# Buffers of the second block laid out anew: 21 places for expert chunks, another order of their first loads, the second norm's rows loaded last

**Profiler page.** One profiled execution on the slowest core, in us unless ns is written; L12 is line 12 of the kernel. 1 busy time (PEld: TensorE's weight loads), 2 busy tenths in 40 slices (PEclk: granted clock), 3 DMA queues, 4 the chain that ended last, 5 costly groups with the idle time before them and its releaser, 6 DMA issues.

```text
span 1793.8 us, 26178 instructions
## 1 busy us (share of the span) xinstructions
PE 1637.8 (91%) x10696; PEld 1288.2 (72%) x10696; DVE 1084.7 (60%) x1540; ACT 745.7 (42%) x974; POOL 0.2 (0%) x4
## 2 busy tenths in 40 slices
PE   7999999999999999999999899868779989997776
PEld 6877799998877798998887676435368767653433
DVE  6966767877886768877587662221265965412124
ACT  4666444554546535454456541101044564211111
POOL 0000000000000000000000000000000000000000
PEclk9999999999999999999999999989889999899888
DMA  7543346554563445555643499999945427899996
GB/s 257 181 150 135 129 165 203 172 199 148 180 194 102 160 134 188 187 179 153 208 154 122 164 406 381 417 416 414 401 146 181 165 94 289 351 413 416 413 416 240
DMA packets 174272, 422.55 MB, mean 236 GB/s; under 512 B 15984, under 2 KB 68568, under 8 KB 157528
## 3 DMA queue, kind: packets, MB, share of 16 engines
q1 hardware_dynamic: 174168, 421.07, 64.3%
HBM read 419.99 MB, written 1.05 MB: 235 GB/s over the span
## 4 chain that ended last, share of the span: by engine, by line
PE 63%; DMA 15%; DVE 12%; SPq 4%; ACT 3%; issue 3%; DVEq 0%; ACTq 0%
PE lot L287 16%; PE lot L289 16%; PE lot L288 16%; DVE w_lo L257 4%; PE lot L2248 4%; DMA e_hi<-w_exp_up 3%; SPq L2145 3%; DMA two_e_gates<-w_exp_down 3%; DMA raw<-w_exp_up 2%; ACT w_hi L252 2%; DMA two_e_sqT<-w_exp_up 1%; DMA two_e_gates<-w_exp_up 1%; DMA e_lo<-w_exp_up 1%; PE lot L414 1%; DMA e_hi<-w_exp_down 1%
## 5 line engine op out<-in xcount | busy, mean ns | idle before, releaser
L257 DVE TENSOR_TENSOR w_lo<-raw,w_hi 128x2048 fp32r<-128x2048 f32 (+4 forms) x194 | 431.8, 2230 | 129.0 <-ACT w_hi L252 128.3
L252 ACT ACTIVATE w_hi<-raw 128x2048 fp32r<-128x2048 f32 (+4 forms) x194 | 361.5, 1867 | 152.1 <-PE lot L289 138.1
L287 PE MATMUL lot<-one_hT_hi,w_hi 128*128 128x256 f32 x704 | 199.3, 283 | 0.7 <-issue 0.7
L289 PE MATMUL lot<-one_hT_hi,w_lo 128*128 128x256 f32 x704 | 199.2, 283 | 0.0
L288 PE MATMUL lot<-one_hT_lo,w_hi 128*128 128x256 f32 x704 | 199.2, 283 | 0.0
L287 PE MATMUL lot<-w_hi,two_hT_hi 128*128 128x512 f32 (+1 forms) x448 | 178.9, 399 | 4.7 <-DVE two_hT_lo L380 3.1
L289 PE MATMUL lot<-w_hi,two_hT_lo 128*128 128x512 f32 (+1 forms) x448 | 174.0, 388 | 0.0
L288 PE MATMUL lot<-w_lo,two_hT_hi 128*128 128x512 f32 (+1 forms) x448 | 173.9, 388 | 0.0
L287 PE MATMUL lot<-w_hi,one_hT_hi 128*128 128x512 f32 (+2 forms) x384 | 149.3, 389 | 6.9 <-DVE w_lo L257 5.3
L289 PE MATMUL lot<-w_hi,one_hT_lo 128*128 128x512 f32 (+2 forms) x384 | 145.7, 380 | 0.0
L288 PE MATMUL lot<-w_lo,one_hT_hi 128*128 128x512 f32 (+2 forms) x384 | 145.6, 379 | 0.0
(11 more groups left out here) (431 smaller groups left out, 3256.1 us busy)
## 6 DMA issues: line engine op xcount, KB each, us to landing
raw<-w_in SPq DMA_DIRECT2D x78, 1024.0 KB, 5.0
raw<-ffn_w_up SPq DMA_DIRECT2D x44, 1024.0 KB, 5.1
raw<-ffn_w_down SPq DMA_DIRECT2D x22, 1024.0 KB, 5.0
raw<-w_out SPq DMA_DIRECT2D x16, 1024.0 KB, 5.7
raw<-w_exp_gate SPq DMA_DIRECT2D x14, 1024.0 KB, 18.3
raw<-w_exp_up SPq DMA_DIRECT2D x14, 1024.0 KB, 20.6
two_e_gates<-w_exp_up SPq DMA_DIRECT2D x12, 1024.0 KB, 19.3
e_hi<-w_exp_up SPq DMA_DIRECT2D x10, 1024.0 KB, 22.3
```

The costliest lines, as they stand in the source:

```text
L252: act.activation(K.hi[:, r, 0:n], self.raw(name)[:, 0:n], ACT.Copy).then_inc(K.sig["hi_ready"], 1)
L257: dve.tensor_tensor(K.lo[:, r, 0:n], self.raw(name)[:, 0:n], K.hi[:, r, 0:n].bitcast(F32), ALU.subtract).then_inc(K.sig["lo_ready"], 1)
L287: pe.matmul(out, a[0], b[0], start=start, stop=False)
L289: return pe.matmul(out, a[1], b[0], start=False, stop=stop)
```

**Timings so far.**

| what | before |
|---|---|
| median of 3 runs | 1795.44 us (1791.07 to 1798.85) |
| span of the profiled execution | 1793.8 us |
| TensorE busy | 1637.8 us, 91% |
| VectorE busy | 1084.7 us, 60% |
| ScalarE busy | 745.7 us, 42% |
| read from HBM | 419.99 MB, 235 GB/s over the span |

**Computes.**

```python
def token_mixers(x, cos, sin, w_in, lam_params, subln_g, w_bd, w_bs, w_o, lam_init):
    h = x @ w_in
    dq, dkk, dv, sq, sk, sv, iq, ik, iw, ga, gb = jnp.split(h, points, axis=-1)
...
    ya = diff_attention(dq, dkk, dv, lam)
    ya = (rms_norm_2(ya, subln_g) * (1.0 - lam_init)).reshape(B, S, DIFF_WIDTH)
...
    yb = dsa_attention(sq, sk, sv, iq, ik, iw, topk)
    merged = jax.nn.sigmoid(ga) * (ya @ w_bd) + jax.nn.sigmoid(gb) * (yb @ w_bs)
    return merged @ w_o

def hierarchical_moe(x, w_rg, b_rg, w_re, b_re, w_g, w_u, w_d):
...
    for g in range(N_GROUPS):
        hg = jax.nn.silu(jnp.einsum('nd,edf->nef', xt, w_g[g])) * jnp.einsum('nd,edf->nef', xt, w_u[g])
        y = y + jnp.einsum('nef,efd->nd', hg * comb[:, g, :, None].astype(hg.dtype), w_d[g])
```

**Change tried.** Block two's tiles are laid out anew. The projections' tile `pr` is split into `prq`, `prv` and `pri`; the causal mask, the rows `ple`, their transpose, `ikT`, `pri` and the second norm's gain and bias share one tile, `e_shared`, which is also a place of the ring. The ring has 20 places, and one more (over `hT_lo`) is used once, for chunk 15. Chunk 0 is loaded at gate chunk g0a, chunks 1 and 2 at g1b once `sqT` is transposed, over `prq`; the other first loads come in the order of the chunks. The second norm's rows are loaded behind the last down chunks instead of ahead of the reloads. The weights of the second input go to `dqT` instead of a raw buffer. The mask is loaded in each layer. The second input's gate stays in PSUM after its sigmoid, and VectorE multiplies from there (a step of its own, ahead of the addition). E_RAW and E_SPLIT name the places that the next layer's first chunks must wait for.

```diff
--- before.py
+++ after.py
@@ -70,12 +70,14 @@
 NQ = N_E // QE
 KX = 512 // (QE * CAP)
 NX = KD // KX
-E_RING = 17
+E_RING = 20
+E_ONCE = 15
 PLE_AT = {0: 1, 1: 4}
 E_LOTS = 7
 LAST_TURNS = 44
-E_RAW = (0, 10, 8)
-E_SPLIT = ((15, 16), (13, 14), (11, 12))
+E_RAW = (10, 6, 9)
+E_SPLIT = ((15, 16), (11, 12), (13, 14))
+E_LN2 = 19
 FFN_TURN = (6, 2, (1, 1, 2, 2, 0, 0))
 
...
@@ -1851,19 +1853,17 @@
         self.hT_hi = tile("hT_hi", [P, KD, S], F32R)
         self.hT_lo = tile("hT_lo", [P, KD, S], F32R)
         self.gates = tile("gates", [P, T, 2 * D])
-        self.pr = tile("pr", [P, T, C_ATT])
-        self.ln_g = over("ln_g", [P, D], "pr")
-        self.ln_b = over("ln_b", [P, D], "pr", off=4 * KB)
-        self.ple = over("ple", [P, T, S], "pr", off=16 * KB)
+        self.prq = tile("prq", [P, T, 2 * D])
+        self.prv = tile("prv", [P, T, D])
+        self.ln1_g = over("ln1_g", [P, D], "prv")
+        self.ln1_b = over("ln1_b", [P, D], "prv", off=4 * KB)
         self.dqT, self.dkT, self.sqT, self.skT, self.iqT = (tile(n, [P, 4, S]) for n in ("dqT", "dkT", "sqT", "skT", "iqT"))
         self.sT_hi = over("sT_hi", [P, 4, S], "dqT", F32R)
         self.sT_lo = over("sT_lo", [P, 4, S], "dkT", F32R)
+        self.w_ple = over("w_ple", [P, 2, D], "dqT")
         self.yT_hi = tile("yT_hi", [P, 4, S], F32R)
         self.yT_lo = tile("yT_lo", [P, 4, S], F32R)
         self.pl = over("pl", [P, 2, T, 512], "yT_hi")
-        self.ikT = tile("ikT", [P, S])
-        self.pT = over("pT", [P, 2, S], "dqT")
-        self.pgate = over("pgate", [P, 2, T, 512], "dqT")
         self.tmp = tile("tmp", [P, T, D])
         self.scratch = over("scratch", [P, 1024], "tmp")
         self.ik2 = over("ik2", [P, T, 2 * HD], "tmp", off=4 * KB)
@@ -1871,17 +1871,27 @@
         self.pt = tile("pt", [P, D])
         self.ya = tile("ya", [P, T, 512])
         self.nT = over("nT", [P, KD, S], "hT_hi")
-        self.y_hi = over("y_hi", [P, QB, D], "iqT", F32R)
-        self.y_lo = over("y_lo", [P, QB, D], "hT_lo", F32R)
-        self.xw = over("xw", [P, KD, QE * CAP], "hT_lo", off=4 * KB)
+        self.y_hi = over("y_hi", [P, QB, D], "hT_lo", F32R)
+        self.y_lo = over("y_lo", [P, QB, D], "hT_lo", F32R, 4 * KB)
+        self.xw = over("xw", [P, KD, QE * CAP], "iqT")
         self.xg = over("xg", [P, T, KD, P], "tmp")
-        extra = (over("e_p", [P, CHUNK], "p"), over("e_sqT", [P, CHUNK], "sqT"), over("e_pt", [P, CHUNK], "pt"),
-                 over("e_pr0", [P, CHUNK], "pr", off=8 * KB), over("e_pr1", [P, CHUNK], "pr", off=18 * KB),
-                 over("e_gates0", [P, CHUNK], "gates"), over("e_gates1", [P, CHUNK], "gates", off=8 * KB))
+        shared = tile("e_shared", [P, CHUNK])
+        self.pri = over("pri", [P, T, C_GA - C_IQ], "e_shared")
+        self.ple = over("ple", [P, T, S], "e_shared")
+        self.pT = over("pT", [P, 2, S], "e_shared", off=2 * KB)
+        self.ikT = over("ikT", [P, S], "e_shared", off=5 * KB)
+        self.causal = over("causal", [P, T, S], "e_shared", off=6 * KB)
+        self.ln2_g = over("ln2_g", [P, D], "e_shared")
+        self.ln2_b = over("ln2_b", [P, D], "e_shared", off=4 * KB)
         spare = tile("e_spare", [P, CHUNK])
-        self.ring = [K.raw[:, 0, :]] + [t[:, :] for t in extra] + [K.raw[:, 2, :], spare[:, :], K.raw[:, 1, :]] + \
-            [t[:, r, :] for t, r in ((K.plain_hi, 2), (K.plain_lo, 2), (K.plain_hi, 1), (K.plain_lo, 1),
-                                     (K.plain_hi, 0), (K.plain_lo, 0))]
+        e_p, e_sqT, e_pt = (over("e_" + n, [P, CHUNK], n) for n in ("p", "sqT", "pt"))
+        e_prv, e_dqT = (over("e_" + n, [P, CHUNK], n) for n in ("prv", "dqT"))
+        self.ring = [t[:, :] for t in (spare,)] + [self.prq[:, t, :] for t in range(T)] + \
+            [t[:, :] for t in (e_p, e_sqT, e_pt)] + [K.raw[:, 1, :]] + [self.gates[:, t, :] for t in range(T)] + \
+            [K.raw[:, 2, :], K.raw[:, 0, :]] + \
+            [t[:, r, :] for r in (1, 2, 0) for t in (K.plain_hi, K.plain_lo)] + [t[:, :] for t in (e_prv, e_dqT, shared)]
+        assert len(self.ring) == E_RING
+        self.ring.append(over("e_once", [P, CHUNK], "hT_lo")[:, :])
         self.score = tile("score", [P, T, S])
         self.work = tile("work", [P, T, S])
         self.bias = tile("bias", [P, T, S])
@@ -1890,7 +1900,9 @@
         self.back = over("back", [P, QB, S], "work", F32R, KB)
         self.rows01 = over("rows01", [P, T, QE * CAP], "bias")
         self.wrows = over("wrows", [P, T, QE * CAP], "bias", off=KB)
+        assert K.base >= above
         self.w_route = tile("w_route", [P, KD, N_ROUTE])
+        self.tri = over("tri", [P, 2 * P], "w_route")
         self.top8 = tile("top8", [P, T, 8])
         self.wi = tile("wi", [P, T, 8])
         self.lam = tile("lam", [P, 4 * HD + 2])
...
         sp.dma_start(M.pos[:, :], A["positions_2"][0].rearrange("(t p) -> p t", p=P)).then_inc(sig["tables"], 16)
     sp.dma_start(M.inv[:, :], A["c_inv_freq"][0].partition_broadcast(P)).then_inc(sig["tables"], 16)
-    sp.dma_start(M.causal[:, :, :], A["c_causal"]).then_inc(sig["tables"], 16)
...
         self.parts = {"G": KD, "U": KD, "D": T, "p": 4}
 
+    def place(self, name):
+
+        j = self.at[name]
+        return j if j < E_ONCE else j - 1
+
     def slot(self, name):
 
         j = self.at[name]
-        return j % E_RING if j < self.first_more else j - self.first_more
+        if j >= self.first_more:
+            return j - self.first_more
+        return E_RING if j == E_ONCE else self.place(name) % E_RING
 
     def loads(self, name):
 
-        j = self.at[name]
-        if j < self.first_more:
-            return j // E_RING + 1
-        return sum(other % E_RING == self.slot(name) for other in range(self.first_more)) + 1
+        j, slot = self.at[name], self.slot(name)
+        return sum(self.slot(other) == slot for other in self.names[:min(j, self.first_more)]) + 1
+
+    def held_before(self, name):
+
+        j = self.place(name) - E_RING
+        return self.names[j if j < E_ONCE else j + 1]
 
     def landed(self, name):
...
     def load_again(self, sp, name):
 
-        self.wait_out(sp, self.names[self.at[name] - E_RING])
+        self.wait_out(sp, self.held_before(name))
         self.load(sp, name, self.expert(name))
...
 
         lot = self.filled(act, f"P{c}.{t}")
-        act.activation(self.M.pgate[:, c, t, :], self.K.ps[1][:, lot - 2, :], ACT.Sigmoid)\
-           .then_inc(self.L.drained(f"P{c}.{t}"), 1)
-
-    def second_add(self, dve, link, c):
+        gate = self.K.ps[1][:, lot - 2, :]
+        act.activation(gate, gate, ACT.Sigmoid).then_inc(self.K.sig["e_gated"], 1)
+
+    def second_gated(self, dve, c):
 
         M = self.M
         for t in range(T):
+            lot = self.L.use[f"P{c}.{t}"][0]
+            dve.wait_ge(self.K.sig["e_gated"], c * T + t + 1)
+            dve.tensor_tensor(M.pl[:, c, t, :], self.K.ps[1][:, lot - 2, :], M.pl[:, c, t, :], ALU.mult)\
+               .then_inc(self.L.drained(f"P{c}.{t}"), 1)
+
+    def second_add(self, dve, link, c):
+
+        for t in range(T):
             self.drained(dve, f"P{c}.{t}")
-            last = dve.tensor_tensor(M.pgate[:, c, t, :], M.pgate[:, c, t, :], M.pl[:, c, t, :], ALU.mult)
-        link(last)
-        for t in range(T):
             x = self.K.x[:, t, c * 512:(c + 1) * 512]
-            last = dve.tensor_tensor(x, x, M.pgate[:, c, t, :], ALU.add)
+            last = dve.tensor_tensor(x, x, self.M.pl[:, c, t, :], ALU.add)
         link(last)
 
     def piece(self, q, j, lot):
...
@@ -2597,50 +2629,60 @@
                 for c0, c1, w in ((0, N_G, "w_route_group_2"), (N_G, N_ROUTE, "w_route_expert_2")):
                     sp.dma_start(M.w_route[:, :, c0:c1], A[w][layer].rearrange("(k p) c -> p k c", p=P))\
                       .then_inc(sig["w_route"], 16)
-            if name == "bs1":
-
-                L.wait_filled(sp, "saO3")
+            if name == "dq0":
+                if before:
+                    sp.wait_ge(x_sig["n2_normed"], x_sig.at("n2_normed", 2 * T))
+                sp.dma_start(M.causal[:, :, :], A["c_causal"]).then_inc(sig["mask_in"], 16)
+            if name == "g0a":
+                if before:
+                    sp.wait_ge(sig["e_clear"], 1)
+                first_loads(0)
+            if name == "g1b":
+                L.wait_filled(sp, "sqT")
+                first_loads(1, 2)
                 sp.dma_start(M.ple[:, :, :], A["p_2"][layer][0].rearrange("(t p) d -> p t d", p=P))\
                   .then_inc(sig["ple_rows"], 16)
-            if before and name == "bd0":
-                sp.wait_ge(sig["e_clear"], 1)
             if name == "wo00":
-                E.load(sp, E.names[9], E.expert(E.names[9]))
+                L.wait_filled(sp, "saO3")
+                for tile, src in ((M.ln1_g, "ln1_g_2"), (M.ln1_b, "ln1_b_2")):
+                    sp.dma_start(tile[:, :], A[src][layer].partition_broadcast(P)).then_inc(sig["n1_gain"], 16)
             if name == "wo10":
```

(115 more changed lines are left out.)

**Predicted.** Transfers were taken to bind block two's experts. Four chunks fewer behind the release, -20 us over two layers, plus 2 us of TensorE waits gave -18 us: 1777 us, 8 times in 10 between 1768 and 1787.

**Effect.** Faster: a run takes 1.2% less time than it did.

The kernel after takes 1773.09 us, the median of four runs (1771.24 to 1773.42), beside 1795.09 us for the kernel before (four runs too, 1791.07 to 1798.85): a ratio of 0.9876, 95% interval 0.9853 to 0.9899, so 22 us less.

What follows compares the result with a forecast made beforehand.

Steps and rivals of the forecast that it cites:

- What sets the end of the experts' stretch: Block two's experts: stream ends at first release plus chunks without a place, 79 instead of 83; 10.1 us a layer less.
- Three chunks loaded during attention: Three chunks move into attention, where transfer share is 0.47 and 0.24; no saving of their own entered in the sum.
- All places full before the first release: Ahead of the experts' matmuls: about 22 MB still to load after attention, as before; places should still fill in time.
- The second norm's rows behind the last chunk: End of experts: 1 MB lands 2.5 us behind the last chunk, inside a 19 us tail; free, little won.
- The cost in attention: Attention: TensorE's waits for the splits of gate weights may grow by 1 us a layer, +2 us in the sum.
- The danger that the in-order queue would starve the gates: Gates, the other side: in-order queue starves TensorE, 11 us a layer, ending at 1799 us; chance of slower 0.03.

**Why the prediction was right.**

**What sets the end of the experts' stretch: right, and the main cause of the gain.** The prediction took the stretch as a stream of transfers without a gap, from the first time that an expert's matmuls give places back to the last chunk. Its end is then that first release plus the chunks that are not in yet, 2.52 us each. Before, 17 chunks were in at the first release and 83 were not; after, 21 were in and 79 were not. From the first gather of rows for the experts to their last down product the traces show 10.3 us less in one layer and 10.4 us less in the other, where 10.1 us were predicted. The first release itself did not move against the experts' start: it came 7.4 us behind the first gather before, and 7.5 us after. When the kernel after kept everything, but held the loads of four chunks until the first release, it took 1793.5 us instead of 1773.1 us, 20.4 us more for the predicted 20.1 us. With two chunks held it took 1784.4 us, about half of that. So the four more chunks that are in at the first release are the main cause; what else the change gives is another 2 to 4 us, told below under the clock.

**Three chunks loaded during attention: predicted to give nothing of their own, and right.** Loading 3 MB earlier looks like 7.6 us saved in a stretch bound by transfers. But ahead of the first release it is free places that are short, not transfers: the queue already stood still there. With the three chunks put back behind attention the kernel took 1772.3 us, the same as the 1773.1 us with them early; the transfers then ran at 406 to 416 GB/s through the three windows of 5 us that had been at 117, 375 and 179 GB/s. The room was just enough: 6.9 us of gap for 7.6 us of transfers, and the trace has 0.4 us more from the first gather to the last down product. Work taken off a bound resource pays only if the resource has no later gap ahead of the event that restarts it.

**All places full before the first release: right, but not from 1550 us on.** The prediction took both thin places of the kernel before, at 1550 and from 1560 to 1565 us, for a full ring. In the first one the queue waited for one place, that of the second input's weights, 18.5 us long up to 1551.6 us; only behind that chunk was every place full, until the first release at 1560.2 us (the prediction had put it near 1563 us). The sum does not hang on this, since it counts the chunks behind the release and not the length of the gap.

```profile
SPq L2145 <- PE lot L2861: 18.5, 1, 18.5
```

**The second norm's rows behind the last chunk: free, by the trace.** The load of the gain after was issued at 1741.1 us in the second layer and landed 9.9 us later, at 1751.0 us; VectorE first read it at 1759.3 us. The bias landed at 1753.7 us and was first read at 1760.9 us. Before, the gain's load was issued at 1552.0 us, in the window of 158 GB/s, so it too went into a gap. No run changed this alone.

```profile
L2535 DVE SCALAR_TENSOR_TENSOR x<-x,stat,two_ln_g x4: 741/744/746, 1759.3 to 1763.9; 128x512 f32<-128x512 f32 x4
L2685 SPq DMA_DIRECT2D two_ln_g<-ln_g x1: 1227/1227/1227, 1741.1 to 1741.1; - x1
...
DMA to landing us min/median/max: 9.9/9.9/9.9
```

**The cost in attention: mis-sized.** The prediction added 1 us a layer, because the early chunks share the queue with the gates' weights. It was nothing: TensorE was busy 48.77 of 50 us between 1400 and 1450 us after, exactly as before, and from the first layer's last down product to the second layer's first route product the traces have 237.5 us before and 237.1 us after. This term, 2 us over two layers, is half of what the forecast of 1777 us is too high by: without it, 20.1 us less, it would have been about 1774.5 us, against 1773.09 us measured. The danger that the in-order queue would starve the gates (1799 us) did not come.

**What the forecast had no term for.** The kernel before also lost some time to TensorE's clock in the second layer's routing. In the 5 us from 1535 us TensorE was busy 3.79 us at full clock; from 1540 to 1550 us it was granted 0.53 and 0.50 of full speed, which is the lower of its two levels, 1.2 GHz, for all but the first 0.3 us.

```profile
1535.00:1540.00 5.00, 3.79 (x30) 3.21 (x29) 3.70 (x8) 3.41 (x4) 0.00 (x0) 1.00 1.02 423
1540.00:1545.00 5.00, 3.89 (x21) 3.49 (x19) 0.00 (x0) 4.72 (x4) 0.00 (x0) 0.53 1.01 418
1545.00:1550.00 5.00, 5.00 (x9) 2.42 (x9) 3.74 (x22) 0.57 (x3) 0.00 (x0) 0.50 0.89 363
```

In its first layer the same steps had the same pauses, 3.79 and 3.89 of 5 us busy, and kept more of the clock:

```profile
1060.00:1065.00 5.00, 3.79 (x30) 3.14 (x29) 3.75 (x8) 3.35 (x4) 0.00 (x0) 1.00 1.01 419
1065.00:1070.00 5.00, 3.89 (x26) 2.90 (x24) 1.03 (x7) 4.93 (x5) 0.00 (x0) 0.92 1.01 419
1070.00:1075.00 5.00, 4.21 (x10) 1.84 (x8) 4.01 (x23) 1.41 (x3) 0.00 (x0) 0.74 0.91 366
```

From the first route product to the first gather that execution took 15.0 us in the second layer (1537.8 to 1552.8), where the same steps took 12.3 us in its own first layer and in both layers of the kernel after. The Trainium skill, TensorE: Matmul & The Clock Gate, Part 1, calls the slow clock the default and says that activity releases it. The trace agrees in so far as the fall follows a stretch with pauses and the clock is back after a stretch in which TensorE was busy without a pause; that equal pauses cost 10 us of slow clock in one layer and less in the other, it shows too. These 2.7 us are most of the 3.1 us between the two layers that the experts do not explain.

The executions that were only timed say that this is no single chance one. On one chip the kernel before had a mean granted clock of 0.960 to 0.968 in 19 executions, median 0.962. The new layout with only 17 chunks in before the first release, with a ring of 20 places behind it or one 17 deep all through, had 0.962 to 0.968 in 20 executions, median 0.966. The first of these two took 1793.5 us, 4.3 us or 0.2% less than the 1797.8 us of the kernel before (ratio 0.9979, interval 0.9965 to 0.9994). The two executions of the kernel before that were granted 0.968 took 1791.0 and 1791.1 us, no longer than any of the 20 with the new layout (1791.4 to 1796.9 us). So what is left of the change without the four chunks goes with the clock, as far as timed executions can show it. Why the new layout is granted more of it was not tried and stays open.

**What to carry to other kernels.**

When a ring of buffers feeds a stretch that transfers bind, look for the moment at which all places are full and the queue stands still: the end is the first release plus what has no place yet, so each further place that is filled before that moment is worth one chunk's transfer time (here 2.5 us), and loading the same chunks earlier is worth nothing as long as the queue's gap ahead of the release has room for them. Depth of the ring after that moment is worth nothing either while the transfers run full: with 17 chunks in at the first release, a ring 17 deep later took 1793.6 us, and one of 20 places 1793.5 us. Reckon a gap by the bytes that it leaves unmoved, not by the busy share of the DMA engines, which here read 0.55 in a window at 179 GB/s, 43% of 415.

**What the runs showed of the hardware that was not expected.**

The busy share of the DMA engines can overstate what they move when the queue runs dry: at 1535 us a share of 0.43 went with 117 GB/s, 28% of 415. It does not always: a share of 0.90 went with 375 GB/s, 90% of 415. And holding back chunks made no difference to the rate later: the full stretches moved 405 to 418 GB/s in slices of 44 to 45 us, whether they followed a gap of 10 us or none.
